# Two ScalarE-issued down units per expert in a DMA-fed mixture-of-experts kernel

### What does this kernel compute?

```python
D_MODEL = 1024; SEQ = 256; N_EXPERTS = 32; TOP_K = 4; D_FF = 1024
def moe(hn, router_w, router_b, w_gate_up, b_gate_up, w_down, b_down):
    logits = (hn @ router_w + router_b).astype(jnp.float32)
    top_val, top_idx = lax.top_k(logits, TOP_K)
    top_w = jax.nn.softmax(top_val, axis=-1).astype(hn.dtype)
    ...
    def expert_block(args):
        xb, e = args
        gu = xb @ w_gate_up[e] + b_gate_up[e]
        gate = jnp.minimum(gu[:, :D_FF], SWIGLU_LIMIT)
        up = jnp.clip(gu[:, D_FF:], -SWIGLU_LIMIT, SWIGLU_LIMIT)
        act = (up + 1.0) * (gate * jax.nn.sigmoid(SWIGLU_ALPHA * gate))
        return act @ w_down[e] + b_down[e]
    ys = lax.map(expert_block, (xs, block_expert)).reshape(n_slots, d) * slot_w[:, None]
    out = jnp.zeros((n + 1, d), hn.dtype).at[slot_tok].add(ys)
    return out[:n]
```

### Which lines change?

A helper that takes the issuing engine now holds the load. SyncE keeps the four gate/up units of every expert. Units 4 and 5 of each expert are issued on ScalarE's DMA queue, except those of expert 0, which stay with SyncE's first ten loads. ScalarE issues both for expert e+1 in its program for expert e, right behind its copy of the gathered tokens of the next expert and ahead of its sigmoid; each still waits for the unit ten places earlier. Buffers, their order and the arithmetic are the same. (The passes for overfull experts, which this input does not take, are listed only as the diff leaves them.)

```diff
--- before.py
+++ after.py
@@ -389,6 +389,17 @@
             at, loads = place(it, u)
             eng.wait_ge(buffer_in[at], loads * 16)
 
+        def load_expert_unit(eng, it, e, u):
+            at = place(it, u)[0]
+            if u < GU_UNITS:
+                src = w_gate_up[bass.ds(e, 1), u * 2 * P:(u + 1) * 2 * P, :].rearrange(
+                    "e (p r) n -> p (e r n)", r=2)
+            else:
+                v = u - GU_UNITS
+                src = w_down[bass.ds(e, 1), v * 4 * P:(v + 1) * 4 * P, :].rearrange(
+                    "e (p r) n -> p (e r n)", r=4)
+            eng.dma_start(buffer_of(it, u)[:], src).then_inc(buffer_in[at], 16)
+
         def taken(tile):
 
             by_act = MIX_UNITS[tile][0] in BY_ACT
@@ -460,17 +471,6 @@
                                      b_gate_up[:, q * HALF:(q + 1) * HALF]).then_inc(bias_in, 16)
                 load_unit(n)
 
-            def load_expert_unit(it, e, u):
-                at = place(it, u)[0]
-                if u < GU_UNITS:
-                    src = w_gate_up[bass.ds(e, 1), u * 2 * P:(u + 1) * 2 * P, :].rearrange(
-                        "e (p r) n -> p (e r n)", r=2)
-                else:
-                    v = u - GU_UNITS
-                    src = w_down[bass.ds(e, 1), v * 4 * P:(v + 1) * 4 * P, :].rearrange(
-                        "e (p r) n -> p (e r n)", r=4)
-                sp.dma_start(buffer_of(it, u)[:], src).then_inc(buffer_in[at], 16)
-
             def wait_split(n):
                 sp.wait_ge(lo_dve, n + 1)
                 sp.wait_ge(lo_pool, n + 1)
@@ -481,7 +481,7 @@
                     return
 
                 def load_first(i):
-                    load_expert_unit(0, 0, i) if i < EXPERT_UNITS else load_expert_unit(1, 1, i - EXPERT_UNITS)
+                    load_expert_unit(sp, i // EXPERT_UNITS, i // EXPERT_UNITS, i % EXPERT_UNITS)
 
                 sp.wait_ge(attn_taken, PAIRS)
                 sp.wait_ge(a_hi_ready, KC + 1)
@@ -514,12 +514,12 @@
                 for u in range(EXPERT_UNITS):
                     if isinstance(it, int):
                         i = it * EXPERT_UNITS + u
-                        if i < BUFFERS:
+                        if i < BUFFERS or u >= GU_UNITS:
                             continue
                         sp.wait_ge(unit_used, N_MIX + i - BUFFERS + 1)
                     else:
                         sp.wait_ge(unit_used, it * EXPERT_UNITS + (N_MIX + u + 1 - EXPERT_UNITS))
-                    load_expert_unit(it, e, u)
+                    load_expert_unit(sp, it, e, u)
 
             def finish(r):
 
@@ -1088,6 +1088,12 @@
                 used = it * EXPERT_UNITS + N_MIX
                 act.wait_ge(gathered, g + 1)
                 act.copy(xg_sb, ps[:, XG, :]).then_inc(xg_ready, 1)
+                if isinstance(it, int) and it + 1 < EXPERTS:
+                    for u in range(GU_UNITS, EXPERT_UNITS):
+                        i = (it + 1) * EXPERT_UNITS + u
+                        if i >= BUFFERS:
+                            act.wait_ge(unit_used, N_MIX + i - BUFFERS + 1)
+                            load_expert_unit(act, it + 1, e + 1, u)
                 act.wait_ge(gate_ready, it + 1)
                 act.activation(sig_sb, gate_sb, ACT.Sigmoid, scale=SWIGLU_ALPHA).then_inc(sig_ready, 1)
                 act.wait_ge(unit_used, used + GU_UNITS)
```

### Where does the old version spend its time?

One profiled execution on the slowest core, in us unless ns is written; L12 is line 12 of the kernel. 1 busy time (PEld: TensorE's weight loads), 2 busy tenths in 40 slices (PEclk: granted clock), 3 DMA queues, 4 the chain that ended last, 5 costly groups with the idle time before them and its releaser, 6 DMA issues.

```text
span 1230.5 us, 14432 instructions
## 1 busy us (share of the span) xinstructions
PE 1194.2 (97%) x6200; PEld 601.8 (49%) x6200; DVE 331.8 (27%) x649; ACT 297.6 (24%) x486; POOL 155.3 (13%) x60
## 2 busy tenths in 40 slices
PE   8999999999999999999999999999999999999995
PEld 8989888787333333433333333343333333333332
DVE  4737932353111112211211111211121111111113
ACT  5856544433111111111111111111111111111112
POOL 3563366762000000000000000000000000000000
PEclk9999999999999999999999999999999999999998
DMA  9965345679899999999999999999999999999993
GB/s 275 323 183 170 111 142 200 239 266 370 353 431 426 427 429 427 428 427 427 428 426 429 427 428 427 427 427 428 428 427 429 426 428 428 428 428 426 428 428 156
DMA packets 65379, 454.10 MB, mean 369 GB/s; under 512 B 6528, under 2 KB 27136, under 8 KB 40736
## 3 DMA queue, kind: packets, MB, share of 16 engines
q1 hardware_dynamic: 65312, 453.14, 90.2%
HBM read 452.07 MB, written 1.05 MB: 368 GB/s over the span
## 4 chain that ended last, share of the span: by engine, by line
PE 73%; DMA 19%; DVE 3%; ACT 2%; SPq 1%; POOL 1%; issue 1%; DVEq 0%; ACTq 0%
PE ps L839 27%; DMA buffer<-in_w_gate_up 18%; PE ps L892 16%; PE ps L660 10%; PE ps L637 6%; PE ps L786 3%; PE ps L804 2%; PE ps L806 2%; PE ps L833 2%; PE ps L877 1%; ACT area_b L1097 1%; PE ps L798 1%; DMA ring<-in_w_in 1%; DVE w_lo L1138 1%; POOL w_lo L547 1%
## 5 line engine op out<-in xcount | busy, mean ns | idle before, releaser
L839 PE MATMUL ps<-buffer,area_b 128*64 128x512 f32 x2048 | 463.1, 598 | 14.3 <-DMA buffer<-in_w_gate_up 14.3
L839 PEld LDWEIGHTS ps<-buffer,area_b 128*64 128x64 f32 x2048 | 140.7, 137 | 304.7 <-issue 272.0
L892 PE MATMUL ps<-buffer,area_b 128*64 128x512 f32 x1024 | 228.5, 599 | 3.7
L547 POOL TENSOR_TENSOR w_lo<-ring,w_hi 128x1024 fp32r<-128x1024 f32 x44 | 140.2, 3187 | 132.8 <-ACT w_hi L946 120.1
L1375 DVE TENSOR_SCALAR area_a<-ps 128x512 f32<-128x512 f32 x32 | 22.1, 692 | 449.0 <-PE ps L839 449.0
L892 PEld LDWEIGHTS ps<-buffer,area_b 128*64 128x64 f32 x1024 | 71.0, 138 | 135.7 <-issue 126.7
L1391 DVE SCALAR_TENSOR_TENSOR y_lo<-ps,w_slot,y_hi 128x512 fp32r<-128x512 f32 x64 | 48.1, 751 | 273.8 <-ACT y_hi L1103 242.6
L946 ACT CAST w_hi<-ring 128x2048 fp32r<-128x2048 f32 x43 | 82.1, 1910 | 98.3 <-PE ps L660 61.3
L637 PE MATMUL ps<-a_hi,w_hi 128*128 128x256 f32 x320 | 92.4, 289 | 4.3 <-DVE a_lo L1251 3.6
L637 PE MATMUL ps<-a_lo,w_hi 128*128 128x256 f32 x320 | 91.3, 285 | 0.0
L637 PE MATMUL ps<-a_hi,w_lo 128*128 128x256 f32 x320 | 91.2, 285 | 0.0
(11 more groups left out here) (155 smaller groups left out, 1017.0 us busy)
## 6 DMA issues: line engine op xcount, KB each, us to landing
buffer<-in_w_gate_up SPq DMA_DIRECT2D x128, 2048.0 KB, 31.2
buffer<-in_w_down SPq DMA_DIRECT2D x64, 2048.0 KB, 32.6
ring<-in_w_in SPq DMA_DIRECT2D x32, 1024.0 KB, 6.3
ring<-in_w_conv_out SPq DMA_DIRECT2D x4, 1024.0 KB, 5.1
ring<-in_w_attn_out SPq DMA_DIRECT2D x4, 1024.0 KB, 5.0
ring<-in_w_out SPq DMA_DIRECT2D x4, 1024.0 KB, 5.0
h_tok<-in_x SPq DMA_DIRECT2D x2, 512.0 KB, 4.1
out_hidden<-area_a SPq DMA_DIRECT2D x4, 256.0 KB, 2.6
```

Source lines behind the costliest of these rows:

```text
L547: pool.tensor_tensor(w_lo[n % AHEAD][:, UNIT // 2:], ring[:, n % RING, UNIT // 2:], w_hi[n % AHEAD][:, UNIT // 2:].bitcast(F32), ALU.subtr ...
L839: mm = pe.matmul(ps[h * SLOTS:(h + 1) * SLOTS, GATE + b, :], xg_t[:, 2 * (u % 2) + r2, (u // 2) * SLOTS:(u // 2 + 1) * SLOTS], buffer_of(i ...
L892: return pe.matmul(ps[h * SLOTS:(h + 1) * SLOTS, Y0 + n, :], act_t[:, r2, v * SLOTS:(v + 1) * SLOTS], buffer_of(it, GU_UNITS + v)[:, lo:lo ...
```

### How fast was the old version?

| what | value |
|---|---|
| time, median of 3 runs | 1231.6 us (1230.04 to 1234.18) |
| the profiled execution: its time, its span | 1232.32 us, 1230.5 us |
| TensorE busy | 1194.2 us, 97% of the span |
| ScalarE busy | 297.6 us, 24% |
| DMA traffic | 454.10 MB, of it 453.14 MB in one queue |
| chain of waits that ended last | TensorE 73%, DMA 19% |
| TensorE idle before gate/up matmuls, waiting for a load | 14.3 us |
| ScalarE's copy of the gathered tokens (L1090) | 586 ns each, 32 times |
| from issue of a gate/up load to its landing, median | 31.2 us |

### What was expected?

The prediction took the transfers as the bound, with the 16 DMA engines full at 427 to 428 GB/s. It added 9.8 us (order) and 2.4 us (start), 12.2 us in all, to reach about 1243.5 us, range 1232 to 1251.

### Did it help?

The kernel now needs 0.94% more time.

The kernel takes 1243.28 us (median of 4 runs, 1240.93 to 1244.67) against 1232.01 us for the kernel before beside it: a ratio of 1.0094, 95% interval 1.0078 to 1.0111, 0.94% slower. The forecast was 1243.5 us, slower. The profiled execution has a span of 1242.9 us, against 1230.5 us.

A forecast was written before the change was run, and what follows sets the result against it.

The forecast's parts named there:

- the order of landing: At the last expert: both down units land ahead of unit 3, which comes last, two transfers of 4.9 us: 9.8 us later.
- a second queue adds no rate: Where the change acts: the 16 DMA engines are already full at 427 to 428 GB/s, so only order and request time change.
- The 2.4 us of the start: Expert 1's down units, asked for late: 6.2 us of transfer lost, 3.8 us regained in holes, net 2.4 us later.
- ScalarE: right: ScalarE's issuing of the down units: the engine is 24% busy and the issues cost nothing that shows.
- better fed engines: Rival, last third: two queues feed the engines some 2% better, TensorE's waits vanish, about 1218 us; chance of faster 0.09.
- service by order of issue: Milder rival: engines serve both queues by order of issue, only the start counts, 1234 us; chance of within 0.3% 0.13.
- Contention spread over all experts: Rival from the follow-ups, no chance given: sharing engines costs a little in every expert; last eight put back, about 1240.4 us.

### Why was the prediction right, and the step in it that was wrong?

The forecast was 1243.5 us, the sum of 9.8 us for the order of landing and 2.4 us for a late request at the start, on 1231.6 (which is 1243.8 by the figures as they stand). Measured: 1243.28 us, a ratio of 1.0094 (1.0078 to 1.0111). Below, a unit is one load of 2.10 MB; an expert, counted from 0, has gate/up units 0 to 3 and then down units 4 and 5.

**The main cause** is the order of landing. ScalarE's two down units share the 16 DMA engines with older gate/up requests and overtake them (17.1 us from issue to landing instead of 32.6; gate/up 40.7 instead of 31.2), at an unchanged total rate of 427 to 428 GB/s. So TensorE gets each expert's last gate/up unit two units, 9.8 us, later, while data that it can't use yet lies in the buffers. With the order of use restored for the last eight experts alone, 23 of 31 pairs of down units still on ScalarE's queue, the kernel took 1234.45 us: 0.24% (0.08 to 0.39) over the kernel before instead of 0.94%. The difference is 8.6 us of 1231.6, give or take some 3 us by the two intervals. With only the last expert's pair on ScalarE's queue and all else as before it took 1241.66 us, 0.88% (0.62 to 1.13) over. One pair in the stretch that is bound by transfers is enough; 30 more, and the late start with them, add less than these runs can resolve.

**That a second queue adds no rate: right.** From 350 us on the DMA engines were full before, and moved 427 to 428 GB/s with one queue and with two (before that the stream has holes: 361 GB/s from 300 to 350 us in the kernel before, 336 after). The Trainium skill, page "DMA: Bandwidth & Descriptors", section "Issuing engines are not separate DMA queues", says that transfers issued by different engines run on the same 16 DMA engines and interleave; the trace agrees, with the same rate and the same busy share of the 16 engines for both kernels. The same page, section "Queues, rings and completion order", says that each DMA engine takes turns between the queues that have work; the trace agrees: from 1185 to 1204 us, while the last expert's two down units came in, ScalarE's queue moved 4.10 MB and SyncE's 4.03. The two down units were asked for at 1181.3 and 1181.7 us and landed 14.3 and 23.7 us after that.

**The 9.8 us: right in size, wrong in place.** The forecast said that overtaking costs nothing until the last expert, whose unit 3 then lands last. With the last expert's pair alone put back on SyncE's queue, 1241.44 us was measured, 1.8 us less than the changed kernel (0.6 us by the ratios) and not 9.8. What the runs showed in its place: TensorE needs 27.9 us for an expert and the transfers 29.4, so the stock of loaded units shrinks by 1.5 us per expert until it is gone. Overtaking takes 9.8 us off that stock. In expert 10, where neither kernel waits, TensorE began unit 3 at 599.2 us before and at 599.6 after; it had landed at 581.0 before, 18.2 us ahead, and at 594.7 after, 4.9 us ahead. The 13.7 us of later landing are 9.8 of order and some 4 of transfer missed by 400 us. So the stock was gone nine experts earlier: TensorE first waited for a load at 684 us, in expert 13, where the kernel before did so at 925 us, in expert 22. From 684 us on it fell back against the kernel before by some 1.5 us an expert, until that one ran out as well, and then stayed 14.3 to 14.8 us behind up to unit 3 of expert 30. Such a lag can be given back only by 1.5 us an expert, TensorE's margin over the transfers: 1.8 us came back with one expert in order of use, 7.7 with four, 8.8 with eight (differences of medians, against 1243.28; by the ratios to the kernel before 0.6, 6.9 and 8.6).

**That the sum came out is in part luck.** The 9.8 us counted at the end and the lag on the way are the same two units, so the wrong place did not change the sum. And the last unit 3 landed 13.9 us later in the traces, not 12.2: the transfers as a whole ended 4.1 us later instead of 2.4, about 1 us of it scatter from ahead of the first expert. The spans still differ by 12.4 us only, because the kernel before lost 1.7 us that the changed one did not: its last 16 gate/up matmuls ran partly at half clock and took 5.35 us, against 3.65. Whether its other executions lost them too, no trace shows.

**The 2.4 us of the start: right in kind, and in size as far as it can be measured.** With one queue and the late request alone the kernel took 1234.65 us, 0.32% (0.14 to 0.49) or 3.9 us over the kernel before, and the trace of the changed kernel shows the lost transfer in the first experts, 36 GB/s from 310 to 315 us where 413 flowed. The forecast counted 6.2 us of lost transfer and took 3.8 off it for later holes that would fill; this filling was there too (426 and 433 GB/s from 325 to 335 us, against 318 and 210). What it left out is the next expert: the transfers, nearer to idle than before, run short once more at 345 us (328 GB/s), as expert 2's down units are also asked for late. Asking early for expert 1's pair alone only moved the hole there: 1242.84 us, no better by more than the scatter. Repeats of an untouched start differ too: from 300 to 350 us the kernel before moved 361 GB/s, and the kernel with only the last pair on ScalarE's queue, whose start is the same, 348, which is 1.5 us of transfer. The five traces in which all these early requests come late moved 318 to 343 GB/s; their mean of 331 lies 2.8 us of transfer under the mean of those two.

**ScalarE: right.** Its busy time of 297.6 us in both kernels says little, since issues are not counted as busy. But its sigmoid, the first work behind the issues, was released by VectorE's result in the changed kernel as in the one before (all of the 215.3 us of idle time ahead of it, and of 201.0 before), so the issues held nothing up.

Of the rivals, better fed engines (1218 us) is refuted by the unchanged rate, and service by order of issue (1234 us) by the landing times. Contention spread over all experts, raised afterwards, is refuted by the kernel with the last eight pairs put back, where it asked for about 1240.4 us and 1234.45 was measured.

### What carries over to other kernels?

Where the DMA engines are full, a second queue is a change of priority, not more bandwidth: what is put there overtakes older requests, and each byte that lands before it is needed delays one that is needed now, by its own transfer time, once. Keep loads in order of use in one queue; to give the second queue only what is needed first follows from this, but no run here tried it. And where an engine is nearly as slow as the transfers, a delay is not undone at the end: it goes back only at the difference of the two periods (here 1.5 us in 29.4), so trace a late unit back to where the stock ran out.

### What did the runs show that was not expected?

The matmuls of the last unit 3 ran at a lower clock in the kernel before. Its windows there with these matmuls, and then those of the kernel after:

```profile
1200.00:1205.00 5.00, 3.27 (x12) 1.22 (x13) 0.00 (x0) 0.00 (x0) 0.00 (x0) 0.78 0.98 412
1204.00:1206.00 2.00, 2.00 (x6) 0.49 (x4) 0.49 (x1) 0.00 (x0) 0.00 (x0) 0.50 0.84 352
1205.00:1210.00 5.00, 5.00 (x23) 2.70 (x20) 2.98 (x6) 1.22 (x2) 0.00 (x0) 0.88 0.58 245
1202.27 5.35 PE L839 MATMUL ps<-buffer,area_b 128*64 128x512 f32 x16 [1.73 <-DMA buffer<-in_w_gate_up]
```

```profile
1215.00:1220.00 5.00, 3.83 (x17) 1.30 (x18) 1.08 (x2) 0.76 (x2) 0.00 (x0) 1.00 0.05 20
1216.17 3.65 PE L839 MATMUL ps<-buffer,area_b 128*64 128x512 f32 x16 [1.44 <-DMA buffer<-in_w_gate_up]
```

After an idle gap of 1.73 us the granted clock was 0.50 of full speed, the 1.2 GHz level, from 1204 to 1206 us (0.78 and 0.88 are means over windows that hold both levels), and 16 matmuls took 5.35 us; after a gap of 1.44 us in the kernel after it stayed at 1.00, the 2.4 GHz level, and they took 3.65. These 1.7 us cover the 1.5 us by which the span grew less than the landing moved.

The length of the gap alone does not decide it. In the kernel with one queue and late requests the same 16 matmuls took 3.65 us after a gap of 1.81 us. In the kernel with only the last pair on ScalarE's queue, 16 down matmuls took 5.35 us after a gap of 2.98 us, and the next 16 took 3.65 after a longer one, 3.76 us. What does decide it was not tested.
